# Leaving out TensorE's products on constants between two expert layers

**Profiler page.** The page is one execution under the profiler, slowest core; times in us unless marked ns, Lnnn a source line. Parts: engine busy times, 40 slices in busy tenths (PEclk is TensorE's granted clock), DMA queues, the critical chain, the costliest instruction groups (busy, mean ns, idle before and its releaser), DMA issues.

```text
span 974.8 us, 10340 instructions
## 1 busy us (share of the span) xinstructions
PE 898.0 (92%) x4431; PEld 496.0 (51%) x4431; DVE 323.6 (33%) x606; ACT 182.2 (19%) x350; POOL 60.1 (6%) x80
## 2 busy tenths in 40 slices
PE   2699999998999998989999999996988999999995
PEld 0376766567565677574443444432664434444431
DVE  2434347587302214331212222315341222232213
ACT  3124234222012532211101101100211101011100
POOL 3100000000306200100000000002000000000000
PEclk9799999999996977959999999998979999999998
DMA  9967765161849302898999999999306999999951
GB/s 359 410 255 304 298 233 220 67 259 63 219 139 171 14 1 87 323 430 330 409 421 430 428 428 425 428 416 428 121 31 263 409 423 428 428 426 428 428 217 44
DMA packets 34993, 283.67 MB, mean 291 GB/s; under 512 B 3039, under 2 KB 4119, under 8 KB 16513
## 3 DMA queue, kind: packets, MB, share of 16 engines
q1 hardware_dynamic: 32896, 277.88, 69.3%
q0 software_dynamic: 1824, 4.54, 4.3%
q10 hardware_dynamic: 224, 0.56, 0.2%
HBM read 281.92 MB, written 1.05 MB: 290 GB/s over the span
## 4 chain that ended last, share of the span: by engine, by line
PE 86%; DVE 6%; DMA 3%; ACT 2%; issue 2%; POOL 0%; ACTq 0%; POOLq 0%; SPq 0%; DVEq 0%
PE bank L834 23%; PE bank L854 12%; PE bank L826 6%; PE bank L866 6%; PE bank L530 4%; DMA sb_ring<-in_w_mod 3%; PE bank L616 3%; PE bank L613 3%; PE bank L588 3%; PE bank L589 3%; PE bank L590 3%; PE bank L664 2%; PE bank L690 2%; PE bank L700 2%; PE bank L786 2%
## 5 line engine op out<-in xcount | busy, mean ns | idle before, releaser
L834 PE MATMUL bank<-sb_ring_b,sb_moe_arena 128*64 128x512 f32 x512 | 141.3, 594 | 3.7 <-ACT sb_moe_arena L1146 3.7
L834 PE MATMUL bank<-sb_ring,sb_moe_arena 128*64 128x512 f32 x512 | 141.2, 594 | 0.0
L834 PEld LDWEIGHTS bank<-sb_ring_b,sb_moe_arena 128*64 128x64 f32 x512 | 44.9, 137 | 72.0 <-issue 72.0
L834 PEld LDWEIGHTS bank<-sb_ring,sb_moe_arena 128*64 128x64 f32 x512 | 44.7, 137 | 69.0 <-issue 69.0
L854 PE MATMUL bank<-sb_ring,sb_moe_arena 128*64 128x512 f32 x256 | 70.8, 595 | 3.5 <-ACT sb_moe_arena L1177 3.5
L854 PE MATMUL bank<-sb_ring_b,sb_moe_arena 128*64 128x512 f32 x256 | 70.8, 595 | 0.0
L826 PEld LDWEIGHTS bank<-sb_moe_arena 128*128 128x128 f32 x512 | 61.2, 199 | 16.0 <-issue 16.0
L826 PE MATMUL bank<-sb_moe_arena 128*128 128x128 f32 x512 | 64.2, 286 | 4.5 <-DVE sb_moe_arena L1593 4.5
L530 PE MATMUL bank<-sb_ring,sb_small 128*32 128x512 f32 x384 | 50.7, 655 | 18.6 <-DMA sb_ring<-in_w_mod 16.5
L1146 ACT ACTIVATE sb_moe_arena<-bank,sb_mod2T 128x128 f32<-128x128 f32 (+1 forms) x72 | 28.0, 469 | 176.5 <-PE bank L826 167.2
L866 PE MATMUL bank<-sb_moe_arena 128*128 128x512 f32 x128 | 57.7, 594 | 2.9 <-issue 2.9
(11 more groups left out here) (227 smaller groups left out, 1070.2 us busy)
## 6 DMA issues: line engine op xcount, KB each, us to landing
sb_ring<-in_w_mod SPq DMA_DIRECT2D x24, 2048.0 KB, 12.3
sb_ring_b<-in_w_gate SPq DMA_DIRECT2D x16, 2048.0 KB, 14.1
sb_ring_b<-in_w_up SPq DMA_DIRECT2D x16, 2048.0 KB, 16.1
sb_ring<-in_w_down SPq DMA_DIRECT2D x16, 2048.0 KB, 19.4
sb_ring<-in_w_gate SPq DMA_DIRECT2D x16, 2048.0 KB, 15.0
sb_ring_b<-in_w_down SPq DMA_DIRECT2D x16, 2048.0 KB, 17.6
sb_ring<-in_w_up SPq DMA_DIRECT2D x16, 2048.0 KB, 16.7
sb_ring<-in_w_in SPq DMA_DIRECT2D x8, 2048.0 KB, 17.6
```

The source lines that it names most:

```text
L834: last = mm(bank[64 * e:64 * e + 64, :], xT[:, k, 64 * e:64 * e + 64], w[e][:, k * F:(k + 1) * F], start=k == 0, stop=k == KC - 1, tile_po ...
```

**Timings so far.**

| | before |
|---|---|
| time, median of 3 (lowest, highest) | 974.56 us (966.68, 977.02) |
| the profiled execution: time; span | 976.7 us; 974.8 us |
| granted TensorE clock, mean over the span | 0.945 |
| TensorE busy | 898.0 us (92%), 4431 matmul instructions |
| VectorE busy | 323.6 us (33%) |
| ScalarE busy | 182.2 us (19%) |
| GpSimd busy | 60.1 us (6%) |
| TensorE's share of the chain that ended last | 86% |
| read from HBM | 281.92 MB, 290 GB/s over the span |

**Computes.**

```python
def reference(...):
    for layer in range(2):
        ...
        if layer % 2 == 0:
            y_c, y_l = even_mixer(...)
        else:
            y_l = pool_mixer(u_l, w_pool[j], pool_scale[j])
        h_l = h_l + g1 * y_l
        h_l = h_l + g2 * grouped_moe(modulate(rms_norm(h_l, norm2_g[layer]), sh2, sc2),
                                     w_router, b_router, w_gate[layer], w_up[layer], w_down[layer])
    return rms_norm(h_l, final_g)

def pool_mixer(u, w_pool, pool_scale):
    ...
        outs.append(jnp.einsum('bld,de->ble', mean - uf[:, :, ch], w_pool[g]))
    return jnp.concatenate(outs, axis=-1) * pool_scale

def grouped_moe(u, w_router, b_router, w_gate, w_up, w_down):
    s = jax.nn.sigmoid(u @ w_router)
    ...  # best group of 4 experts, best 2 in it, gates normalised over the two
    for e in range(N_EXPERTS):
        h = jax.nn.silu(u @ w_gate[e]) * (u @ w_up[e])
        y = y + gates[..., e:e + 1] * (h @ w_down[e])
    return y
```

**Patch.** The function `keep_clock` and its three calls are removed: eight products ahead of pooling's first block, five behind its second block, and four behind the router in layer 1. All 17 write PSUM banks whose contents nothing reads.

```diff
-            def keep_clock(bank, n):
-
-                for _ in range(n):
-                    mm(psum[bank][:], ident, cst[:, 0:F], start=True, stop=True)
-
             def route(l):
...
                 if l == 0:
                     spread(len(S_AT) + 1)
                     spread(len(S_AT) + 2)
                     pe.wait_ge(bc_out, len(S_AT) + 1)
-                else:
-                    keep_clock(7, 4)
                 pe.wait_ge(s["picked"], l + 1)
...
             pe.wait_ge(MAIN["sc_add"], 4 * PAIRS)
-            keep_clock(6, 8)
             pe.wait_ge(pool_u, NT)
             pe.wait_ge(s_bands, 16)
...
                     last.then_inc(pool_y, 1)
-            keep_clock(0, 5)
             moe(1)
```

**Forecast.** TensorE was taken to decide, so only the start of layer 1's experts could move. Terms -1.6 + 1.5 + 0.9 + 0.1 = +0.9 us gave about 975.5 us, range 967 to 980 us.

**Outcome.** Run time went up by 0.61%.

| | before | after |
|---|---|---|
| median time | 974.56 us | 979.82 us (978.55 to 981.75) |
| ratio to before (95% interval) | 1 | 1.0061 (1.0032 to 1.0091) |
| profiled execution: time; span | 976.7; 974.8 us | 978.75; 976.9 us |
| mean granted clock, profiled execution | 0.945 | 0.935 |
| TensorE busy | 898.0 us | 886.4 us |

The kernel became slower by 0.6%, some 5 us. It was measured a second time, with other runs: 981.39 us against 975.69 us, ratio 1.0067 (1.0033 to 1.0100). The ratios go by fast runs alone, so that of this second measurement runs of 1551.66, 978.54 and 978.38 us (before) and of 4983.15 us (after) are left out. TensorE has 34 matmul instructions and 11.6 us of busy time less, and the end comes later.

The account below looks back on a forecast made before the run.

Parts of the forecast that it names:

- transposes: Ahead of the router, after the wait for the norm: without the five products they cost about 0.5 us more.
- That the experts' part stays as it is, and only its start moves: Layer 1's experts: TensorE busy nearly all the time, weights ahead of it, so they take as long as before.
- The early start of pooling: Pooling's first block: without the eight products ahead it starts near 682.2, 3.2 us sooner.
- What pooling's first block loses: Pooling's start: runs at half clock for about 3.2 us and loses 1.6 us, net -1.6 us.
- The second block: Pooling's second block, between the expert layers: given no term in the sum, so 0 us.
- The router: Layer 1's router: its 32 products take 6.83 us instead of 5.82; with the transposes +1.5 us.
- The ranks: Behind the choice of experts: five pairs of rank products, 0.22 us each, double, about +0.9 us.
- The gather: First gather of layer 1: starts at half clock in both layers already, so +0.1 us.
- The way in which it could become slower: Pooling's two blocks (6.9 and 7.1 us) at half clock throughout: with the rest about +13 us, 988 us.

Follow-up runs that it names:

- run 2: No label, but part of "a run 2 us above the median": the first profiled execution of the kernel before, unchanged, 976.7 us.

**Why the prediction was wrong.**

The main cause of the slowdown: with the products on constants gone, TensorE spends about 41 us instead of about 16 us of the stretch between the expert layers (from layer 0's last scatter product to layer 1's first gate product) at 1.2 GHz, waits included, and the short products of that stretch are on the path that sets the end. Over four traces of the kernel before, this stretch took 61.0, 60.8, 58.9 and 59.0 us; over three of the changed kernel 63.4, 65.5 and 65.4 us. The means, 59.9 and 64.8 us, differ by 4.8 us, and the medians by 5.3 us (979.82 and 974.56 us). Everything behind the stretch takes 242.9 to 243.0 us in all seven; what lies ahead of it takes 0.7 us more in the mean of the three than of the four, no more than it varies within either (670.5 to 672.1 and 670.6 to 673.3 us).

The forecast was that the 17 products could go at a cost of 0.9 us, nothing that would show. The steps of it that failed: it had pooling's first block lose 1.6 us, which lost 2.3 to 3.1 us; it put the second block at nothing, which cost 1.1 us in the mean; it took too long a router as the base, by which the router's part cost 1.7 us instead of 1.0; and it had the first gather at half clock with or without the products, where leaving them out cost 1.3 us instead of 0.1.

Windows of 665 to 750 us show the clock (third number from the right); first the kernel before, its run of 974.25 us:

```profile
665.00:750.00 85.00, 69.41 (x306) 42.37 (x305) 34.46 (x80) 16.23 (x32) 7.69 (x6) 0.92 0.46 187
```

then the changed kernel, its run of 982.18 us:

```profile
665.00:750.00 85.00, 56.20 (x234) 39.15 (x232) 32.01 (x75) 14.25 (x27) 7.68 (x6) 0.76 0.39 156
```

With two levels only, time at half clock is twice the missing share: 2 x 0.08 x 85 = 13.6 us and 2 x 0.24 x 85 = 40.8 us. The four traces of before give 0.88, 0.90, 0.92 and 0.92, the three after 0.76 each.

That it is TensorE's activity, and nothing about the program's layout, was shown by keeping all 17 products in place but only 8 columns wide instead of 512: 980.45 us against 974.16 us, ratio 1.0048 (1.0018 to 1.0077), with pooling's first block at 9.4 us and the router at 7.0 us, as with the products gone.

Where the time went in us, as the distance between the starts of consecutive steps, mean of the traces (the last scatter by its end, the end of pooling's first block by the start of the products behind it; differences before rounding):

| part of the stretch | before (4) | after (3) | difference | prediction |
|---|---|---|---|---|
| last scatter to end of pooling's first block | 21.8 | 21.2 | -0.6 | -1.6 |
| to the first transposes (second block, norm) | 13.8 | 14.9 | +1.1 | 0 |
| transposes | 3.2 | 3.6 | +0.3 | +0.5 |
| router and choice of experts | 11.2 | 12.9 | +1.7 | +1.0 |
| ranks | 3.5 | 4.5 | +1.0 | +0.9 |
| first gather, to the first gate product | 6.4 | 7.7 | +1.3 | +0.1 |
| sum | 59.9 | 64.8 | +4.8 | +0.9 |

Point by point:

- **That the experts' part stays as it is, and only its start moves:** right, to 0.1 us.
- **The early start of pooling:** right. The constants held it back; without them it starts 11.4 us after the last scatter instead of 14.4 to 15.1 us, so 3.0 to 3.7 us sooner.
- **What pooling's first block loses:** mis-sized, the first step that failed. The prediction let the clock return after 3.2 us, which is what the constants took in one trace, and took it over to pooling's own products. In the changed kernel it returned 4.5, 6.1 and 6.0 us after pooling's first product, and the block took 9.4, 10.2 and 10.1 us instead of 7.1. Other traces of the kernel before show the delay already: the constants ran 4.8 to 5.1 us at half there, which cost only the 0.5 to 0.6 us by which pooling then started later. The gain left is 0.6 us, not 1.6.
- **The second block:** put at nothing without a reason, the second step that failed. In two of three traces of the changed kernel the clock, back for about 7 us, fell again as the block began, and it took 8.8 us instead of 7.1. This happened in none of the four traces of before, and it happened in the trace with only the eight products ahead of pooling left out (ratio 1.0058, 1.0019 to 1.0097), which had been expected to gain 0.7 us.
- **The router:** mechanism right, base too high, a term of 1.0 us that measured 1.7. The prediction took 5.8 us for the router's products before, from one trace; the other three have 4.9 to 5.0 us. After, they take 7.0 us, all at half clock.
- **The ranks:** right, +1.0 us against 0.9. With only the four products behind the router left out, each pair of rank products took 0.43 us instead of 0.22.
- **The gather:** the third step that failed. The prediction read in one trace of before that it starts at half clock anyway (5.19 us; another has 5.44). In the two traces nearest to the median it runs at full clock, 3.8 us: the clock had risen during the four products behind the router, at 718.6 and 719.6 us, and held to the gather's end. After, it takes 5.7 to 6.1 us, and with only those four products left out it took 6.6 us.
- **The way in which it could become slower** (pooling's short products don't lift the clock, +13 us): too strong. They lift it, but late, after 4.5 to 6.1 us.

The terms for pooling's first block, the router and the gather came from one trace, a run 2 us above the median, in which the clock rose early in the first constants (after 3.1 us, elsewhere 4.8 to 5.1), fell early in the router (after 1.3 us, elsewhere 2.2 to 2.3) and fell once more at the gather (as in one other trace of three). The fall in the second block is in no trace of the kernel before, so more of those would not have shown it.

Taking out one group at a time cost 0.6% (the eight), 0.3% (the five) and 0.4% (the four), and all together 0.6%. The three make 1.3%, twice the whole. With intervals of 0.3 to 0.4% either way on each this is only just clear of noise. The traces point the same way: with any one group missing the gather already took 6.6 to 6.8 us, more than the 5.7 to 6.1 us with all of them missing. Each of these three is a single trace.

The Trainium skill, page "TensorE: Matmul & The Clock Gate", section "Part 1: The HAM clock gate (the "warmup" mystery)", says that the window of the clock's monitor is free-running, so that the number of slow products varies from run to run of the same kernel, and that for modeling "the ramp penalty is <1% of a typical kernel span". The traces agree with the first: the rise came 3.1 to 5.1 us after the first constant product in four runs of one kernel. They agree with the second for a single rise: pooling's first block, 2.3 to 3.1 us longer, is 0.2 to 0.3% of the span, and the whole change, with several falls and rises, is 0.6%.

**What to carry to other kernels.**

Products whose results nobody reads can be worth their place on TensorE when short steps on the critical path follow a pause: here leaving them out gave 34 instructions back and cost 0.6%. Judge them by the granted clock of the products behind them, and by the whole chain behind them, not only by the next block. Where the clock rises and falls within the stretch, one trace is one draw; take the terms of a sum from several traces or widen the range by what one more or one fewer fall costs (1.4 to 1.7 us here).

**What the runs showed of the hardware.**

- The clock also fell while TensorE was busy. The router's products are 16 columns wide; in the kernel before, run of 974.25 us, the clock fell at 711.7 us, 2.2 us into them, with TensorE counted busy all the time (here in the window 710 to 712, and at half in the next):

```profile
710.00:712.00 2.00, 2.00 (x19) 2.00 (x18) 0.46 (x2) 0.26 (x1) 0.00 (x0) 0.93 0.00 0
712.00:714.00 2.00, 2.00 (x11) 2.00 (x11) 0.00 (x0) 0.00 (x0) 0.00 (x0) 0.50 0.00 0
```

- The spread of the kernel before (963.5 to 978.5 us over the runs of all comparisons) has its largest step elsewhere. The profiled run with the eight products ahead of pooling left out (971.71 us) reached the stretch 8 us sooner than the kernel before did, at 662.8 instead of 670.8 us; the program is the same up to there. Windows of the attention stage, first before, then that run:

```profile
300.00:310.00 10.00, 10.00 (x32) 6.68 (x30) 1.38 (x2) 2.53 (x6) 5.68 (x10) 0.50 0.91 140
310.00:320.00 10.00, 10.00 (x36) 6.85 (x35) 2.34 (x4) 2.84 (x6) 2.79 (x5) 0.60 0.67 34
```

```profile
300.00:310.00 10.00, 10.00 (x61) 7.07 (x59) 3.20 (x5) 4.77 (x11) 5.97 (x10) 1.00 0.96 144
310.00:320.00 10.00, 10.00 (x53) 5.90 (x51) 2.14 (x4) 4.59 (x11) 6.82 (x11) 1.00 0.95 58
```

In this run the clock didn't fall there. That the fastest runs of the kernel before (near 964 us, mean clock 0.957 to 0.959 against about 0.946) are of this kind is likely but not shown: none of them was traced. Why it falls in most runs and not in others stays open too.
